# The Fourier stage cut into small units inside attention, one instruction stream per engine

**Profiler page.** The page is one execution under the profiler, slowest core; times in us unless marked ns, Lnnn a source line. Parts: engine busy times, 40 slices in busy tenths (PEclk is TensorE's granted clock), DMA queues, the critical chain, the costliest instruction groups (busy, mean ns, idle before and its releaser), DMA issues. The chain is left out here.

```text
span 2675.4 us, 56763 instructions; the slowest of 8 cores (2663.0 to 2675.4 us)
## 1 busy us (share of the span) xinstructions
PE 2460.4 (92%) x20560; PEld 1554.5 (58%) x20560; DVE 1276.8 (48%) x2732; ACT 1728.9 (65%) x2212; POOL 267.6 (10%) x239
## 2 busy tenths in 40 slices
PE   5999899999999999999976679999999999999997
PEld 2444455555555555555543448585858485858584
DVE  2553124343233233433337348484848484747473
ACT  3333799999999999999974335353535353535352
POOL 1110000000000000000000023030303030313131
PEclk9999999999999999999985679999999999999999
DMA  9997800000000000000002674242424241424141
...
DMA packets 126347, 196.61 MB, mean 73 GB/s; under 512 B 74688, under 2 KB 87616, under 8 KB 124736
## 3 DMA queue, kind: packets, MB, share of 16 engines
...
## 5 line engine op out<-in xcount | busy, mean ns | idle before, releaser
L399 PE MATMUL pc<-VA,Eb 128*128 128x129 bf16 x8192 | 662.1, 222 | 8.4 <-DVE Oul L503 1.4
L399 PEld LDWEIGHTS pc<-VA,Eb 128*128 128x128 bf16 x8192 | 479.9, 98 | 263.4 <-issue 223.6
L435 ACT ACTIVATE Eb<-pb,colb 128x1024 bf16<-128x1024 f32 x512 | 586.1, 1145 | 32.0 <-PE pb L386 24.1
L435 ACT ACTIVATE Eb<-pa,colb 128x1024 bf16<-128x1024 f32 x512 | 586.8, 1146 | 14.5 <-PE pa L386 14.5
L850 PE MATMUL pc<-Wdn,aT 128*128 128x512 bf16 x1408 | 309.1, 379 | 6.6 <-DVE x L991 5.5
L802 POOL TENSOR_TENSOR aT<-tgv 128x512 bf16<-128x512 f32 x176 | 224.0, 1274 | 836.9 <-ACT tgv L914 821.0
L839 PE MATMUL pc<-mixT,wup 128*128 128x258 bf16 (+1 forms) x1920 | 240.2, 276 | 20.5 <-ACT mixT L899 10.4
L503 DVE COPY Oul<-pc 128x387 f32<-128x387 f32 x180 | 81.6, 509 | 347.3 <-PE pc L399 347.3
L839 PE MATMUL pa<-mixT,wup 128*128 128x258 bf16 (+1 forms) x1920 | 237.5, 275 | 0.0
L850 PEld LDWEIGHTS pc<-Wdn,aT 128*128 128x128 bf16 x1408 | 136.7, 98 | 168.6 <-issue 8.4
L382 PE MATMUL pb<-QT,KT 64*128 64x512 bf16 x1024 | 201.4, 382 | 30.9 <-ACT Eb L435 9.5
...
## 6 DMA issues: line engine op xcount, KB each, us to landing
wup<-wup_s SPq DMA_DIRECT2D x176, 512.0 KB, 3.2
...
wup_s<-w_up POOLq DMA_DIRECT2D x16, 704.0 KB, 16.8
...
```

What stands on the lines that cost most here:

```text
L399: ins = e.matmul(acc_ap(idx), lhsT=Eb[:, si % 3, c, j * 128:(j + 1) * 128], rhs=VA[:, kt, h, :], start=(opens and idx % 3 == 0), stop=(clo ...
L435: e.activation(out=Eb[:, si % 3, :, :].rearrange("p c n -> p (c n)"), in_=ps[:, 0:1024], func=AF.Exp, bias=colb[:, h, a + 28:a + 29], scal ...
```

**Timings so far.**

- median of 3 runs: 2675.26 us (2673.0 to 2679.78)
- profiled execution: its own time: 2676.89 us
- span of its slowest core: 2675.4 us
- spans of the 8 cores: 2663.0 to 2675.4 us
- PE busy: 2460.4 us, 92%
- ACT busy: 1728.9 us, 65%
- DVE busy: 1276.8 us, 48%
- POOL busy: 267.6 us, 10%

**Task.**

```python
h = rmsnorm(x, g_mix[l])
z = h @ w_in[l]                       # 1024 -> 2048: q 512, k 512, v 512, u 512
o_da = diff_attention(q, k, v, lam, slopes)     # 4 heads, two softmaxes each, ALiBi
o_da = rmsnorm(o_da, g_subln[l], SUBLN_EPS) * (1.0 - lambda_init)
o_ft = fourier_mix(u, w_ft[l])        # Re(fft2 over positions and 128 channels), then w_ft
mixed = jnp.concatenate([o_da.reshape(B, S, DA_WIDTH), o_ft], axis=-1)
x = x + mixed @ w_out[l]
h = rmsnorm(x, g_ffn[l])
up = centred_dwconv(h @ w_up[l], w_conv[l], b_conv[l])
x = x + (jax.nn.silu(gate) * val) @ w_down[l]   # then a final rmsnorm
```

**Change tried.** Four things are changed together.

- **One stream per engine.** The stages' functions are called one behind the other in one block (`sync`, `pool`, `tensor`, `scalar`, `vector`), without barriers. Every SBUF tile is placed by hand (`at`), so that a tile of a later stage lies where an earlier one has been read for the last time, and waits stand for that: the MLP's down weights are loaded behind the last use of `pt`.
- **The Fourier stage is cut into 160 units** (64 z, 64 y, 32 f), of which six stand in each attention block from the second on (`slot_places`): z and y by turns in the blocks 1 to 22, f from block 24 on. A unit stands on TensorE between QK of step s+2 and PV of step s. All write the bank of `pt`, viewed as float32 (`ptf`), one at a time (`s_ptf`, `s_pte`), and VectorE alone copies them out. The tables are made by VectorE and ScalarE behind the last twelve projections (`phases`, `sines`), and the combine on VectorE is cut into four parts with places between the units.
- **QK on the full array.** GpSimd copies the queries of a block into `Qp`, one half of the partitions for each of the two score matrices over zeros, and both QK matmuls take all 128 rows of K as weights. The bias matmuls cover only the columns on the wrong side of the diagonal: 128, 256, 256 and 128 columns in the four steps. The column where the sums are opened moves from 4r to 4r+2.
- **The head of the MLP** stands behind attention at once: two output projections, the last attention transposes (`turn_last`), then the other tiles. VectorE first combines the last block.

In the rows of instructions a name that ends in a number is a tile placed by hand.

```diff
-        def sb(name, shape, dt, stack=st):
-            return stack.enter_context(nc.sbuf_tensor(name, shape, dt))
...
-        with ExitStack() as phab:
-            QT = sb("QT", [128, NH, S_LEN], BF16, phab)
...
-                def group_of(n, r, kt):
-                    return groups_before[n] + (1 if r > 0 and kt >= 4 * r else 0)
-                def closes(r, kt):
-                    return kt == 4 * r - 1 or kt == NT - 1
...
-                            ins = e.matmul(ps[:, c * 512:(c + 1) * 512], lhsT=KT[c * 64:(c + 1) * 64, h, kt * 128:(kt + 1) * 128], rhs=QT[c * 64:(c + 1) * 64, h, r * 512:(r + 1) * 512], start=True, stop=not inr)
-                        if inr:
-                            e.wait_ge(s_Bt, 4 * (h + 1))
-                            for c in range(2):
-                                ins = e.matmul(ps[:, c * 512:(c + 1) * 512], lhsT=ident16[:], rhs=Bt[:, a, :], start=False, stop=True)
...
-                for b in range(NB1):
-                    e.wait_ge(s_yev, b + 1)
-                    e.dma_start(out=y_s[b, :, :], in_=Yb[b % 4][:]).then_inc(s_yst[b % 4], 16)
...
-                def step_z(b):
-                    ps = pa[:, (b % 2) * 512:(b % 2 + 1) * 512]
-                    if b >= 2:
-                        e.wait_ge(s_zev, b - 1)
-                    for g in range(4):
-                        for ri in range(2):
-                            ins = e.matmul(ps[ri * 64:(ri + 1) * 64, g * 128:(g + 1) * 128], lhsT=mixT[:, 4 + g, b:S_LEN:64], rhs=G[:, g, ri * 128:(ri + 1) * 128], start=(g == 0), stop=(g == 3))
-                    ins.then_inc(s_z, 1)
...
-                def step_y(b):
-                    ps = pb[:, (b % 2) * 512:(b % 2 + 1) * 512]
-                    if b % 16 == 0:
-                        e.wait_ge(s_MB, b // 16 + 1)
-                    e.wait_ge(s_zev, b + 1)
-                    if b >= 2:
-                        e.wait_ge(s_yev, b - 1)
-                    e.matmul(ps, lhsT=MB[:, b, :], rhs=Zb[b % 4][:], start=True, stop=True).then_inc(s_y, 1)
...
+    def at(name, shape, dt, off):
+        return nc.alloc_sbuf_tensor_at(name, shape, dt, offset=SB0 + off)
...
+        Bt = at("Bt", [128, NH, 2, 256], F16, R_O + 33984)
...
+        Qp = at("Qp", [128, 2, 2, 512], BF16, R_O + 73152)
...
+        MB = at("MB", [128, 64, 128], BF16, H_O)
...
+        Eb = at("Eb", [128, 3, 2, 512], BF16, E_O)
+        on_t = at("on_t", [128, 4, 128], BF16, E_O + 6144)
+        Y2 = [at("Y2_%d" % i, [128, 8, 512], BF16, KT_O + 8192 * i) for i in range(3)]
...
+        def phases(e, c):
+            if c == 0:
+                e.wait_ge(s_xnA, NT)
+            if c >= 4:
+                e.wait_ge(s_MB, c - 3)
+            for i in range(8):
+                e.scalar_tensor_tensor(out=PH[c % 4][:, i, :], in0=kp[:], scalar=row[:, 8 * c + i:8 * c + i + 1], in1=offt[:], op0=ALU.mult, op1=ALU.add).then_inc(s_phs, 1)
+            e.wait_ge(s_phs, 8 * (c + 1))
+            e.tensor_single_scalar(out=PH[c % 4][:], in_=PH[c % 4][:], scalar=4095, op=ALU.bitwise_and).then_inc(s_ph, 1)
+        def sines(e, c):
+            e.wait_ge(s_ph, c + 1)
+            e.activation(out=MB[:, 8 * c:8 * c + 8, :], in_=PH[c % 4][:], func=AF.Sin, scale=SC4096, bias=nbias[:, 0:1]).then_inc(s_MB, 1)
...
+                for n in range(2):
+                    e.wait_ge(*evicted(12 * n))
+                    for c in range(2):
+                        rows = slice(c * 64, c * 64 + 64)
+                        e.tensor_copy(out=Qp[rows, n, c, :], in_=QT[rows, 0, n * 512:(n + 1) * 512]).then_inc(s_qp, 1)
...
+                                    if sp == NSP:
+                                        sines(e, oi // 2)
...
+                                if sp == NSP and oi % 2 == 1:
+                                    phases(e, (oi + 1) // 2)
...
+                        if t == NT - 1:
+                            phases(e, 0)
...
+            def group_of(n, r, kt):
+                return 2 * n + (1 if kt >= 4 * r + 2 else 0)
+            def closes(r, kt):
+                return kt == 4 * r + 1 or kt == NT - 1
+            def slot_places(r):
+                opening = 4 * r + 2
+                return sorted([0, opening] + [k for k in (7, 11, 15, 19, 23) if abs(k - opening) >= 3][:4])
+            def unit_at(n, r, kt):
+                places = slot_places(r)
+                if n < 1 or kt not in places:
+                    return None
+                if n < F0:
+                    u = 6 * (n - 1) + places.index(kt)
+                    return None if u >= 128 else ("z" if u % 2 == 0 else "y", u // 2)
+                m = 6 * (n - F0) + places.index(kt)
+                return None if m >= 32 else ("f", m)
...
+            def combine_places(r):
+                return {0: (4, 8, 12, 16), 1: (2, 8, 12, 16), 2: (2, 4, 6, 12)}.get(r, (2, 4, 6, 9))
...
+                for b in range(64):
+                    e.wait_ge(s_pte, use_no[("y", b)] + 1)
+                    e.dma_start(out=y_s[b, :, :], in_=Yb[b % 2][:]).then_inc(s_yst[b % 2], 16)
+                for i in range(2):
+                    e.wait_ge(s_yst[i], 16 * 32)
+                src = y_s.rearrange("b (r k) c -> r b k c", r=2)
+                for q in range(8):
+                    if q < 3:
+                        e.wait_ge(s_qk, 8 * NT * (q + 1))
+                    else:
+                        e.wait_ge(s_ptf, use_no[("f", 4 * q - 9)] + 1)
+                    for ro in range(2):
+                        e.dma_start(out=Y2[q % 3][ro * 64:(ro + 1) * 64, :, :], in_=src[ro, :, q * 8:(q + 1) * 8, :]).then_inc(s_y2[q % 3], 16)
...
+                        e.wait_ge(s_qk, NT * (n - 1))
+                        for c in range(2):
+                            rows = slice(c * 64, c * 64 + 64)
+                            e.tensor_copy(out=Qp[rows, n % 2, c, :], in_=QT[rows, h, r * 512:(r + 1) * 512]).then_inc(s_qp, 1)
...
+                    wrong = {0: (0, 128, 0, 128), 1: (0, 256, 0, 0), 2: (256, 512, 1, 0), 3: (384, 512, 1, 0)}.get(a)
+                    ps = pa if si % 2 == 0 else pb
+                    if kt == 0:
+                        e.wait_ge(s_qp, 2 * (n + 1))
+                    if si >= 2:
+                        e.wait_ge(s_exp, si - 1)
+                    for c in range(2):
+                        ins = e.matmul(ps[:, c * 512:(c + 1) * 512], lhsT=KT[:, h, kt * 128:(kt + 1) * 128], rhs=Qp[:, n % 2, c, :], start=True, stop=wrong is None)
+                    if wrong is not None:
...
+                        for c in range(2):
+                            ins = e.matmul(ps[:, c * 512 + lo:c * 512 + hi], lhsT=ident16[:], rhs=Bt[:, h, side, m0:m0 + hi - lo], start=False, stop=True)
+                    ins.then_inc(s_qk, 1)
...
+                def unit(kind, i):
+                    e.wait_ge(s_pte, use_no[(kind, i)])
+                    if kind == "z":
+                        for g in range(4):
+                            for ri in range(2):
+                                ins = e.matmul(ptf[ri * 64:(ri + 1) * 64, g * 128:(g + 1) * 128], lhsT=mixT[:, 4 + g, i:S_LEN:64], rhs=G[:, g, ri * 128:(ri + 1) * 128], start=(g == 0), stop=(g == 3))
+                    elif kind == "y":
+                        ins = e.matmul(ptf, lhsT=MB[:, i, :], rhs=Zb[i % 2][:], start=True, stop=True)
+                    else:
+                        q, g = divmod(i, 4)
+                        e.wait_ge(s_y2[q % 3], 32 * (q // 3 + 1))
+                        for k in range(8):
+                            ins = e.matmul(ptf[:, k * 64:(k + 1) * 64], lhsT=Y2[q % 3][:, k, g * 128:(g + 1) * 128], rhs=T2[:], start=(k == 0), stop=(k == 7))
+                    ins.then_inc(s_ptf, 1)
...
+                e.wait_ge(s_evA, 4 * NSP)
+                e.wait_ge(s_evD, 8 * NSP)
+                e.wait_ge(s_vev, NT)
+                e.wait_ge(s_qz, 2)
+                e.wait_ge(s_G, 2)
+                qk(0)
+                qk(1)
+                e.wait_ge(s_MB, 8)
...
+                        qk(si + 2)
+                    if unit_at(n, r, kt):
+                        unit(*unit_at(n, r, kt))
+                    av(si)
...
+            def b_vector(e):
+                def unit_out(kind, i):
+                    e.wait_ge(s_ptf, use_no[(kind, i)] + 1)
+                    if kind == "z":
+                        e.tensor_copy(out=Zb[i % 2][:], in_=ptf).then_inc(s_pte, 1)
+                    elif kind == "y":
+                        if i >= 2:
+                            e.wait_ge(s_yst[i % 2], 16 * (i // 2))
+                        e.tensor_copy(out=Yb[i % 2][:], in_=ptf).then_inc(s_pte, 1)
+                    else:
+                        e.tensor_copy(out=out_cols(i), in_=ptf.rearrange("p (k n) -> p n k", k=8)).then_inc(s_pte, 1)
...
+                    if n >= 1:
+                        for part, place in enumerate(combine_places(r)):
+                            if kt == place:
```

(30 more changed lines are left out.)

1066 lines of the change are left out of this document (496 added, 570 removed).

**Forecast.** It took attention as bound by ScalarE, by TensorE in four bias steps a block, and the stage behind it as half clocked with gaps. 2676.9 + 31 + 11.6 - 171 = 2548.5, predicted 2549 us; range 2500 to 2620, likeliest case 2525 to 2580.

**Outcome.** Faster: a run takes 4.8% less time than it did.

The changed kernel takes 2543.6 us (median of 4 runs, 2541.8 to 2562.7) against 2676.7 us, a ratio of 0.952 with an interval of 0.947 to 0.957. The forecast was 2549.

A forecast was written before the change was run, and what follows sets the result against it.

The forecast's parts named there:

- QK on the full array: Attention steps: TensorE's 0.89 us a step unchanged, score-buffer loop 1.01 us a step, +0.3 us a block, slack gone.
- Narrow bias: Four bias steps of each attention block: TensorE needs 1.00, 1.11, 1.11, 1.00 us; -0.9 us a block.
- The units: Fourier units in attention steps: loss 0.62 us per z, 0.10 per y, 0.30 per f; attention +31 us, other terms included.
- The small activations: Once per attention block, a gap of 1.51 us where 1.00 is usual: loss some 0.55 us with its tail.
- Tables: Tables made behind the projection, ahead of the first exponential: +11.6 us, bounds +5 and +20.
- The shift of the projection: During the last projections, small matmuls for `G` and three sines add some 3 us.
- The stage that goes: Between attention and MLP: 201.9 us become 31 up to the first up matmul, bounds 27 and 40; gain 171.
- The chain of tiles: Head of the MLP, behind the last rows at 13.6 us: five tiles in turns of some 3.5 to 4 us.
- A: Rival in attention: the units hide, attention 0 instead of +31 us, time 2518; chance 0.18.
- B: Rival in attention: it becomes TensorE bound, steps 1.09 us, +125 us, time 2642, with half of it 2595; chance 0.15.
- C: Rival in attention: the bank of `pt` serialises, 160 units waiting 2 us each, +320 us, time 2869; chance 0.04.
- D: Rival in attention: nothing is saved because f is late, waiting for y in DRAM; no time of its own; chance below 0.01.

The follow-up runs named there:

- e2: The changed kernel with QK as two 64-row matmuls straight from QT again and no copies into Qp: 2510.6 us (0.940).
- e6: The kernel before with one part of the change alone, QK as two full-array matmuls on Qp, filled by GpSimd: 2693.0 us (1.0069).
- e1: The changed kernel without the 160 Fourier units, the stores of y and the loads of Y2: 2519.3 us (0.941).
- e3: The changed kernel with each block's two small activations replaced by nine small GpSimd operations: 2547.4 us (0.951).
- e11: The changed kernel with table phases worked out only for the first four parts, the other four sines taken of old values: 2536.5 us, single run.
- e4: The changed kernel with the residuals moved between the parts of the last combine and the last turn one tile later: 2545.7 us (0.951).

**Why the prediction held, step by step, and where it missed.**

The mechanism (a saved stage, paid for by units on TensorE's path) was as forecast; four terms were mis-sized and partly cancel: attention -8.5, tables -2.6, head +3.1, MLP +4.7, together -3.3, from 2548.5 to 2545.2. That the total came within 4 us is thus in part luck.

*QK on the full array.* Loop 1.005 to 1.01 us a step, slack gone: shown by e2 and, on the other kernel, by e6. The +0.3 a block was right for plain steps. What it leaves out is the openings, which the sum kept at their old price: the first of a block goes from 1.34 to 1.49 (e6), and in a block without units both are 1.49 (e1).

*Narrow bias.* -0.9 a block: bias gaps are 1.11 instead of 1.31 in mid-block, and blocks without units take 33.6 to 34.2 us, forecast 33.9. The gain outweighs the full-array loss: e1's 1092.5 is 14.9 below the 1107.4 of before, 0.47 a block, forecast 0.5.

*The units.* z 0.61 (forecast 0.62), y 0.09 (0.10). **The f step was mis-sized**: I took 0.42 us and a loss of 0.30; the step is 1.12 us, a loss of 0.12, and f takes 0.23 from its start until PV starts (1188.76 to 1188.99), its lower bound. The half-clocked row did halve at full clock; that z's spacing had shrunk little was no guide. Blocks with f are 34.6 to 35.2 us, not 35.5 (which by its own terms adds up to 35.3). Blocks with z and y average 35.5, forecast 35.7. **The small activations were mis-sized** too: a loss of 0.44, not 0.55 (e3). Together these make +22.5 of +31.

*Tables.* +9.0 instead of +11.6. The chain was the right one (e11), and VectorE's row of phases and copies took 28.2 us (252.4 to 280.6 on one core) for 28.3. **The shift of the projection was mis-sized**: the last one began at 255.3 instead of 253.5, +1.8 for the +3 of `G` and the sines, and the +1 for the clock did not show.

*The stage that goes.* 34.0 us instead of 31. I had sized VectorE's share right: the last rows stand 13.3 us behind the last PV, forecast 13.6. The clock was right too: one output projection behind a wait of 5.2 us took 6.3 us instead of 3.6, 2.6 of the 3 I had counted. **The chain of tiles was mis-sized**: from the rows to the first up matmul it takes 20.8 us instead of 17.4. The even turns of 3.5 to 4 us leave out that TensorE waits for the norms of the last two tiles:

```profile
1447.25 0.61 PE L869 MATMUL pt<-ident,xn 128*128 128x128 bf16 x8 [3.53 <-DVE xn L1014]
1450.05 1.01 PE L869 MATMUL pt<-ident,xn 128*128 128x128 bf16 x8 [2.19 <-DVE xn L1014]
```

ScalarE's order, which held the square of tile 0 in e4, does not hold it in this kernel: there it starts 0.1 us behind its data.

*The MLP* was left alone in the forecast and took 4.7 us more. The granted clock goes with it. First a stretch of the changed kernel's MLP at half the clock (0.50, 1.2 GHz), then the whole MLP on a core of e2:

```profile
1588.20:1595.00 6.80, 5.86 (x28) 4.11 (x29) 2.77 (x3) 2.01 (x3) 0.00 (x0) 0.50 0.54 189
```

```profile
1411.20:2495.60 1084.40, 1047.33 (x7691) 739.38 (x7688) 682.37 (x884) 503.19 (x808) 223.86 (x176) 1.00 0.34 114
```

Behind the first group of up matmuls the changed kernel has 23.9 us of such stretches on this core (20.5 to 23.9 by core, MLP 1092.1 to 1092.9), the kernel before 13.7 on its own (6.8 to 20.5, MLP 1087.9 to 1090.7). The cores of e1, e2 and e11 that have none take 1084.4 to 1085.3. So 23.9 us of them go with 7 to 8 us of time, and the ten us more with 3 to 5 of the 4.7: an estimate, with some scatter between cores. The stretch shown lies at a change of rounds, where TensorE had been waiting 1.34 and then 1.63 us; the e2 core waits 1.35 and 1.63 there and keeps its clock. Why the changed kernel has more of them stays open.

*Rivals.* A (the units hide) did not happen here, but e2 shows what it wanted: with 0.2 us of slack attention takes 1092.6, below the 1107.4 of before. B (plain steps at 1.05 or more) is out, steps are 1.01. C (the bank serialises) is out: outside openings and bias steps no gap with a unit is above 1.65. D (f comes late) is out: outside openings f steps are 1.12, and at most 1.34 among bias steps.
